# Three norm factors of a hybrid decoder step: 128x264 roots on GpSimd in place of a diagonal and a spreading matmul

## What was changed

For the post, ple and channel norms one matmul with a 128x128 matrix of ones writes the sum of every column to all partitions. VectorE scales these 128x264 values into the buffer `diag` and GpSimd takes the power -0.5 of them all into `r_t`. The diagonal, the spreading matmuls and the copy out of PSUM go for these three; the norm of `x` keeps the old way. The ple norm's factor 0.5 moves into the scaling (by 4.0 under the root).

```diff
+        def stat_everywhere(buf):
+            pe.matmul(ps_p[:, 0:R], ones[:, :], buf[:, :], start=True, stop=True).then_inc(s.sum_done, 1)
...
             def variance_sum():
                 pe.wait_ge(s.ln_centered, l + 1)
                 pe.wait_ge(s.ln_summed, 2 * l + 2)
-                stat_sum(l, ST_LN, acc[3 * l % 2])
-
-            def variance_bcast():
-                pe.wait_ge(s.stat_scaled, stat_at(l, ST_LN))
-                stat_bcast(l, ST_LN)
+                stat_everywhere(acc[3 * l % 2])
...
                 if T_OP + n == T_O + M_DONE + 1:
                     pe.wait_ge(s.sq_used, squares_at(l) + M_DONE)
-                    stat_sum(l, ST_M, acc[(3 * l + 1) % 2])
-            stat_bcast(l, ST_M)
+                    stat_everywhere(acc[(3 * l + 1) % 2])
...
             def sum_e():
                 pe.wait_ge(s.sq_used, squares_at(l) + E_DONE)
-                pe.wait_ge(s.bcast_read, spread_at(l, ST_M))
-                stat_sum(l, ST_E, acc[3 * l % 2])
+                pe.wait_ge(s.stat_scaled, stat_at(l, ST_M))
+                stat_everywhere(acc[3 * l % 2])
 
             three_tiles(l, T_T, S_T, in_b, lambda k: pe.wait_ge(s.h_ready, 4 * l + k // 4 + 1),
-                        {0: sum_e, 3: lambda: stat_bcast(l, ST_E)})
+                        {0: sum_e})
...
+        def stat_wide(l, k, by):
+            width = CONV if k == ST_LN else D_MODEL
+            dve.wait_ge(s.sum_done, stat_at(l, k))
+            v.tensor_scalar(diag[:, :], ps_p[:, 0:R], by / width, by * EPS, ALU.mult, ALU.add).then_inc(s.stat_scaled, 1)
...
-            stat_scale(l, ST_LN, CONV)
+            stat_wide(l, ST_LN, 1.0)
             lo(l, 13, 2)
-            stat_diag(l, ST_LN)
             ret_stats(l, 8)
             gate_in(3)
             lo(l, 13, 3)
-            dve.wait_ge(s.bcast_done, stat_at(l, ST_LN))
+            dve.wait_ge(s.stat_rs, stat_at(l, ST_LN))
             for half in range(2):
                 part = c_buf[:, 4 * half:4 * half + 4, :]
-                v.tensor_tensor(part, part, wide(ps_p[:, 0:R], [P, 4, R]), ALU.mult).then_inc(s.ln_scaled, 1)
+                v.tensor_tensor(part, part, wide(r_t[:, :], [P, 4, R]), ALU.mult).then_inc(s.ln_scaled, 1)
...
-            stat_scale(l, ST_M, D_MODEL)
-            stat_diag(l, ST_M)
-            stat_read(l, ST_M, r_t)
-            dve.wait_ge(s.bcast_read, spread_at(l, ST_M))
+            stat_wide(l, ST_M, 1.0)
+            dve.wait_ge(s.stat_rs, stat_at(l, ST_M))
...
-            stat_scale(l, ST_E, D_MODEL)
-            stat_diag(l, ST_E)
-            stat_read(l, ST_E, r_t, 0.5)
-            dve.wait_ge(s.bcast_read, spread_at(l, ST_E))
+            stat_wide(l, ST_E, 4.0)
+            dve.wait_ge(s.stat_rs, stat_at(l, ST_E))
...
         def root(l, k):
 
             pool.wait_ge(s.stat_scaled, stat_at(l, k))
-            nc.gpsimd.tensor_tensor(rs, st, minus_half, ALU.pow).then_inc(s.stat_rs, 1)
+            if k == ST_X:
+                nc.gpsimd.tensor_tensor(rs, st, minus_half, ALU.pow).then_inc(s.stat_rs, 1)
+            else:
+                nc.gpsimd.tensor_tensor(r_t[:, :], diag[:, :], minus_half[:, 0:1].to_broadcast([P, R]),
+                                        ALU.pow).then_inc(s.stat_rs, 1)
```

More of the change, by code:

```diff
@@ L328, in stat_at, with spread_at @@
         return 4 * l + k + 1
-    def spread_at(l, k):
-        return 3 * l + {ST_X: 1, ST_M: 2, ST_E: 3}[k]
+    def spread_at(l):
+        return l + 1
     def squares_at(l):
@@ L441, in stat_sum, with stat_bcast @@
             mm.then_inc(s.sum_done, 1)
-        def stat_bcast(l, k):
-            pe.wait_ge(s.diag_ready, stat_at(l, k))
+        def stat_everywhere(buf):
+            pe.matmul(ps_p[:, 0:R], ones[:, :], buf[:, :], start=True, stop=True).then_inc(s.sum_done, 1)
+        def stat_bcast(l):
+            pe.wait_ge(s.diag_ready, spread_at(l))
             pe.matmul(ps_p[:, 0:P], ones[:, :], diag[:, 0:P], start=True, stop=True)
@@ L550, in _ @@
                      k_wait=(lambda k: pe.wait_ge(s.xin_ready, KT * l + k + 1)) if j == 0 else None,
-                     among={4: sum_x, 14: lambda: stat_bcast(l,
-                             ST_X)} if j == 1 and l else {13: sum_x} if j == 1 else {})
+                     among={4: sum_x, 14: lambda: stat_bcast(l)} if j == 1 and l else {13: sum_x} if j == 1 else {})
                 if j == 1 and l == 0:
-                    stat_bcast(l, ST_X)
+                    stat_bcast(l)
             with pe.Fori(1, 4) as i:
@@ L573, in variance_sum @@
                 pe.wait_ge(s.ln_summed, 2 * l + 2)
-                stat_sum(l, ST_LN, acc[3 * l % 2])
-            def variance_bcast():
-                pe.wait_ge(s.stat_scaled, stat_at(l, ST_LN))
-                stat_bcast(l, ST_LN)
+                stat_everywhere(acc[3 * l % 2])
             among = {0: {15: lambda: ret_turn(l, 6)}, 1: {9: mean_over_channels},
-                     3: {1: variance_sum, 6: lambda: ret_sample_rows(l, 7)}, 4: {5: variance_bcast,
-                             15: lambda: ret_turn(l, 7)}}
+                     3: {1: variance_sum, 6: lambda: ret_sample_rows(l, 7)}, 4: {15: lambda: ret_turn(l, 7)}}
             for t in range(CT):
@@ L626, in _ @@
                     gemm(l, 2 * i + (T_T // 2 + j // 2), j % 2, 4 * i + (S_T + j), j, 0, KT, in_b)
-            pe.wait_ge(s.bcast_read, spread_at(l, ST_E))
+            pe.wait_ge(s.stat_scaled, stat_at(l, ST_E))
     @block.scalar
@@ L954, in stat_scale, with stat_diag @@
                             ALU.add).then_inc(s.stat_scaled, 1)
-        def stat_diag(l, k):
-            dve.wait_ge(s.stat_rs, stat_at(l, k))
+        def stat_wide(l, k, by):
+            width = CONV if k == ST_LN else D_MODEL
+            dve.wait_ge(s.sum_done, stat_at(l, k))
+            v.tensor_scalar(diag[:, :], ps_p[:, 0:R], by / width, by * EPS, ALU.mult, ALU.add).then_inc(s.stat_scaled, 1)
+        def stat_diag(l):
+            dve.wait_ge(s.stat_rs, stat_at(l, ST_X))
             v.tensor_scalar(diag[:, 0:P], ident, rs[:, 0:1], None, ALU.mult)
@@ L961, in stat_diag, with stat_read @@
                             ALU.mult).then_inc(s.diag_ready, 1)
-        def stat_read(l, k, dst, by=1.0):
-            dve.wait_ge(s.bcast_done, stat_at(l, k))
-            v.tensor_scalar(dst[:, :], ps_p[:, 0:R], by, None, ALU.mult).then_inc(s.bcast_read, 1)
+        def stat_read(l, dst):
+            dve.wait_ge(s.bcast_done, spread_at(l))
+            v.tensor_copy(dst[:, :], ps_p[:, 0:R]).then_inc(s.bcast_read, 1)
         def factors(l):
             at = 6 * l
-            dve.wait_ge(s.bcast_read, spread_at(l, ST_X))
+            dve.wait_ge(s.bcast_read, spread_at(l))
             v.tensor_tensor(r2, rs[:, 0:2], rs[:, 0:2], ALU.mult).then_inc(s.rfac_step, 1)
@@ L1197, in _ @@
             stat_scale(l, ST_X, D_MODEL)
-            stat_diag(l, ST_X)
-            stat_read(l, ST_X, r_x)
-            dve.wait_ge(s.bcast_read, spread_at(l, ST_X))
+            stat_diag(l)
+            stat_read(l, r_x)
+            dve.wait_ge(s.bcast_read, spread_at(l))
             for j in range(4):
```

## What the kernel has to compute

```python
def _rms_norm(x, g):
    y = x * lax.rsqrt(jnp.mean(x * x, axis=-1, keepdims=True) + EPS)
    return y * g

def _layer_norm(x, g, b):
    mu = jnp.mean(x, axis=-1, keepdims=True)
    var = jnp.mean(jnp.square(x - mu), axis=-1, keepdims=True)
    return (x - mu) * lax.rsqrt(var + EPS) * g + b

# in the mixer, group B:  c = silu(_layer_norm(conv(u), g_cn, b_cn)) @ w_pw2 + b_pw2
for i in range(DEPTH):                                   # DEPTH = 2
    hn = _rms_norm(x, g_pre[i])                          # norm "x"
    m, S, buf = _mixer(hn, ...)                          # holds the channel norm ("ln")
    h = x + _rms_norm(m, g_post[i])                      # post norm ("m")
    e = _rms_norm(p[i] @ w_ple[i], g_ple[i])             # ple norm ("e")
    x = h + jax.nn.sigmoid(h @ w_ple_gate[i]) * e
```

## Where the time went without the edit

| | |
|---|---|
| median of 3 runs | 1276.33 us (1274.4 to 1277.7) |
| span of the profiled execution | 1272.7 us |
| TensorE busy | 1218.1 us (96%) |
| VectorE busy | 919.9 us (72%) |
| ScalarE busy | 613.6 us (48%) |
| GpSimd busy | 136.4 us (11%) |
| granted TensorE clock, mean | 0.987 |
| 370 to 390 us, around the channel norm: TensorE busy, clock | 18.99 of 20 us, 0.91 |
| 530 to 550 us, around the post norm: TensorE busy, clock | 11.45 of 20 us, 0.74 |
| 556 to 576 us, around the ple norm: TensorE busy, clock | 20.00 of 20 us, 1.00 |

### Its profile

One profiled execution on the slowest core, in us unless ns is written; L12 is line 12 of the kernel. 1 busy time (PEld: TensorE's weight loads), 2 busy tenths in 40 slices (PEclk: granted clock), 3 DMA queues, 4 the chain that ended last, 5 costly groups with the idle time before them and its releaser, 6 DMA issues.

```text
span 1272.7 us, 25528 instructions
## 1 busy us (share of the span) xinstructions
PE 1218.1 (96%) x9814; PEld 1195.9 (94%) x9814; DVE 919.9 (72%) x1404; ACT 613.6 (48%) x952; POOL 136.4 (11%) x188
## 2 busy tenths in 40 slices
PE   5999999999999999889998999999999999997998
PEld 5999899999989999789998999999999999996998
DVE  6798898888976532477868879988889764326673
ACT  6342555555546444635544335555554554455341
POOL 0000011112100012401110000211111000123000
PEclk9999999999999999989999999999999999997999
DMA  7555654454543553515554565555544445533462
GB/s 266 189 211 189 191 198 170 180 198 174 211 148 141 202 194 118 182 69 197 198 196 170 199 204 193 182 194 191 192 167 167 154 176 186 182 117 132 152 224 89
DMA packets 42595, 225.71 MB, mean 177 GB/s; under 512 B 6176, under 2 KB 12320, under 8 KB 18976
## 3 DMA queue, kind: packets, MB, share of 16 engines
q1 hardware_dynamic: 28800, 201.47, 44.6%
q10 hardware_dynamic: 13728, 23.33, 5.5%
HBM read 210.97 MB, written 13.81 MB: 177 GB/s over the span
## 4 chain that ended last, share of the span: by engine, by line
PE 81%; DVE 9%; issue 4%; ACT 3%; POOL 1%; DMA 1%; ACTq 0%; POOLq 0%; DVEq 0%; SPq 0%
PE ps L424 24%; PE ps L425 23%; PE ps L426 23%; DVE wlo L940 3%; PE ps L487 2%; DVE acc L1247 1%; ACT whi L637 1%; PE ps L517 1%; PE ps L518 1%; PE ps L519 1%; DMA raw<-w_in 1%; DVE tmp L1025 1%; POOL acc L1416 1%; DVE c_buf L1025 1%; PE ps L479 0%
## 5 line engine op out<-in xcount | busy, mean ns | idle before, releaser
L424 PE MATMUL ps<-a_hi,whi 128*128 128x264 f32 x2112 | 612.7, 290 | 27.0 <-DVE wlo L940 13.7
L425 PE MATMUL ps<-a_lo,whi 128*128 128x264 f32 x2112 | 600.9, 285 | 0.0
L426 PE MATMUL ps<-a_hi,wlo 128*128 128x264 f32 x2112 | 600.4, 284 | 0.0
L940 DVE TENSOR_TENSOR wlo<-raw,whi 128x2048 fp32r<-128x2048 f32 x192 | 435.5, 2270 | 217.0 <-ACT whi L637 214.8
L424 PEld LDWEIGHTS ps<-a_hi,whi 128*128 128x128 f32 x2112 | 400.0, 189 | 39.0 <-issue 21.8
L637 ACT ACTIVATE whi<-raw 128x2048 fp32r<-128x2048 f32 (+1 forms) x188 | 351.4, 1873 | 150.2 <-DMA raw<-w_in 71.3
L425 PEld LDWEIGHTS ps<-a_lo,whi 128*128 128x128 f32 x2112 | 400.6, 190 | 0.1
L426 PEld LDWEIGHTS ps<-a_hi,wlo 128*128 128x128 f32 x2112 | 398.5, 189 | 0.0
L424 PE MATMUL ps<-b_hi,whi 128*128 128x264 f32 x672 | 191.1, 284 | 1.6 <-ACT tmp L899 1.6
L425 PE MATMUL ps<-b_lo,whi 128*128 128x264 f32 x672 | 190.4, 283 | 0.0
L426 PE MATMUL ps<-b_hi,wlo 128*128 128x264 f32 x672 | 190.3, 283 | 0.0
(11 more groups left out here) (186 smaller groups left out, 1196.3 us busy)
## 6 DMA issues: line engine op xcount, KB each, us to landing
raw<-w_in SPq DMA_DIRECT2D x112, 1024.0 KB, 4.9
raw<-w_out SPq DMA_DIRECT2D x32, 1024.0 KB, 4.8
raw<-w_gate SPq DMA_DIRECT2D x32, 1024.0 KB, 4.8
s_new<-s_ret ACTq DMA_DIRECT2D x16, 512.0 KB, 5.5
ss_out<-s_new ACTq DMA_DIRECT2D x16, 512.0 KB, 2.9
raw<-w_pw SPq DMA_DIRECT2D x8, 1024.0 KB, 4.8
raw<-w_ple SPq DMA_DIRECT2D x8, 512.0 KB, 3.6
x<-x_t SPq DMA_DIRECT2D x4, 528.0 KB, 9.4
```

Of the source, the lines that this page charges most:

```text
L424: pe.matmul(accum[bank][:, 0:R], whi[:, slot, w:w + P], hi, start=k == 0, stop=False)
L425: pe.matmul(accum[bank][:, 0:R], whi[:, slot, w:w + P], lo, start=False, stop=False)
L426: mm = pe.matmul(accum[bank][:, 0:R], wlo[:, slot, w:w + P], hi, start=False, stop=k == k_tiles - 1)
L940: v.tensor_tensor(wlo[:, slot, 0:cols], raw[:, slot % RAW, 0:cols], whi[:, slot, 0:cols].bitcast(F32), ALU.subtract).then_inc(s.lo_ready, 1)
```

## Timing with the edit

Run time went up by 17.6%.

The kernel became slower: 1501.61 us (median of 4 runs, 1500.73 to 1503.27) against 1277.01 us before (4 runs), ratio 1.176 with a 95% interval of 1.174 to 1.178. That is 224.6 us more, where 64.6 were forecast.

What follows compares the result with a forecast made beforehand. The prediction took TensorE to bound the kernel (busy 1218 of 1272.7 us). Post, channel and ple losses less TensorE's saving, 2 x (14.7 + 11.3 + 8.5 - 2.2) = 64.6 us, gave 1341 us, range 1267 to 1540.

Steps and rivals of the forecast that it cites:

- The new root lasts 19 us: GpSimd's power over 128x264 values: T = 19 us, an estimated third of the 57 us that growth with the columns gives.
- the straight line to 57 us: GpSimd's root, if all 0.65 us for three columns grows with columns: 264 x 0.217 = 57 us, kernel near 1565 us.
- The power is mostly fixed in price, and the kernel gets faster: Strongest opposing case: T = 1.5 us, nothing stalls, post norm gains 2.8 us a layer, TensorE 2.2: 1266 us; faster 0.25.
- Three norms hold TensorE, each by the root's length less what is hidden: Post, channel and ple norms: a slower root costs only where TensorE runs out of work; 14.7, 11.3, 8.5 us lost.
- At the post norm all but 4.3 us of the root counts as loss: TensorE waits for b_lo behind the post norm; each layer gains or loses T - 4.3, so 14.7 us lost.
- At the channel norm 7.7 us of the root are hidden: Last head's root queues behind the new root on GpSimd; T up to about 7.7 us is hidden, 11.3 lost.
- At the ple norm 10.5 us of the root are hidden: Weights wait in the ring some 4.5 us past first use at 566.8; T up to 10.5 hidden, 8.5 us lost.
- TensorE saves 2.2 us a layer by the spreadings that go: About 1 us per spreading behind the channel and ple sums, 2.2 us a layer with the shorter sums.

## Review

### Why the prediction was wrong: the root was sized at 19 us and took 42

The main cause of the slowdown is the power -0.5 on GpSimd over 264 columns: 42.46 us, six times in the kernel, with TensorE idle behind each for 36 to 48 us. With a product in its place, and everything else as changed, the instruction took 0.63 us and the kernel 1259.6 us, 18 us below the time before, where the changed kernel took 1501.6. So the power is not only the main cause but more than all of the loss. The forecast had the mechanism and the direction right and one term of its sum far too small: it expected 64.6 us of loss where 224.6 came, and 141 of the 160 us between them are the length of the root. That 1501.6 us lies inside its range of 1267 to 1540 us owes to the width of the range.

Point by point:

- *The new root lasts 19 us.* This is the step that failed. The forecast saw that the power of 3 columns costs 0.65 us more than a product, drew the straight line to 57 us, and then took a third of it "as a loop amortises part of it". No row showed any amortising. Measured were 0.86 us for 3 columns, 21.43 for 132 and 42.46 for 264: a straight line with 0.4 us fixed and 0.159 us a column. So three quarters of the line to 57 us came, and not a third. The forecast's sum gives 1569 us at 57 (it says near 1565), 67 us above the measured time; at 19 us it was 160 below. That line was too steep because it laid all of the 0.65 us on the columns: three columns at 0.159 are 0.48 of it, and the other 0.17 is fixed.
- *The power is mostly fixed in price, and the kernel gets faster.* This was the forecast's strongest way to the other side, with a root of 1.5 us; by its sum the kernel gains with a root of less than 6.5 us (it says near 6). The root of 42.46 us rules it out, and so does the power over half the columns, which took 21.43 us: only some 0.4 us are fixed.
- *Three norms hold TensorE, each by the root's length less what is hidden.* This held. With 42.45 us in place of 19 the forecast's own sum, 2 x (38.2 + 34.8 + 32.0 - 2.2), gives 205.6 us of loss; 224.6 were measured. With the post norm put back alone 78.7 us came back, and the other two waits kept their size. The remaining 19 us are mostly the hidden parts, which the forecast had too large by about 1.5, 3.3 and 4.1 us a layer (post, channel and ple norm, mean of the two layers).
- *At the post norm all but 4.3 us of the root counts as loss.* Right to about one and a half. The 4.3 are the 4.8 us that the old way took from the end of the sum's scaling to the first use of the factors, less 0.5 for the new scaling (the forecast writes 4.9, which counts from the scaling's start and would give 4.4). That time grew by 38.2 us a layer as the sum has it. TensorE's wait, 48.1 us, is longer than before by 39.6: before, TensorE waited 5.6 us for `b_lo` and spent 2.9 us on the wait for the diagonal and the spreading. Most of the rest is that the first two VectorE steps behind the root now meet two late additions on GpSimd (1.79 and 1.68 us where they took 1.26; with the product in place of the power they took 1.78 and 1.69).
- *At the channel norm 7.7 us of the root are hidden, until TensorE comes to turn the last head's rows.* Too large by about 4 us in the first layer and 2 in the second, where the wait is 37.2 us and not 38.8. In the first layer TensorE came to the turn 8.9 us after the root began. In the kernel before it was 11.3 us (from the scaled sum at 373.7 to the turn at 385.4, less 0.4 for the longer scaling). About 1 us of the difference is the spreading that used to stand ahead of the turn and was gone. Most of the rest is the clock: between 370 and 378 us the granted clock was 0.81 and then 0.77 in the kernel before, and 1.00 in the changed one. The last head's root behind the new root took 4.0 us instead of 2.2. GpSimd's timeline in the first layer shows it:

```profile
375.33 42.45 POOL L1422 TENSOR_TENSOR r_t<-diag,small 128x264 f32<-128x264 f32 x1 [26.44 <-DVE diag L957]
417.75 0.19 POOL L1432 TENSOR_TENSOR small<-small 128x3 f32<-128x3 f32 x1
418.02 1.11 POOL L1434 TENSOR_TENSOR small<-small 128x3 f32<-128x3 f32 x1
419.20 1.75 POOL L1436 TENSOR_TENSOR small<-small 128x3 f32<-128x3 f32 x1
...
421.57 0.20 POOL L1442 TENSOR_TENSOR small<-small 128x3 f32<-128x3 f32 x1
```

  and TensorE's, with the last product before the standstill and the turn after it:

```profile
383.90 0.28 PE L426 MATMUL ps<-a_hi,wlo 128*128 128x264 f32 x1
422.99 0.48 PE L502 MATMUL ps<-cst,og 128*128 128x128 f32 x1 [38.81 <-ACT og L748]
...
423.81 0.59 PE L424 MATMUL ps<-a_hi,whi 128*128 128x264 f32 x1
424.20 0.42 PE L425 MATMUL ps<-a_lo,whi 128*128 128x264 f32 x1
424.42 0.42 PE L426 MATMUL ps<-a_hi,wlo 128*128 128x264 f32 x1
```

- *At the ple norm 10.5 us of the root are hidden.* Too large by 4 us. The forecast let prepared weights keep TensorE busy for another 4.5 us behind the first use of the factors. They did: TensorE stood only 10.9 us after the root began. But 4.5 us of VectorE work (the products with the factors, the first gate, the low part of the next weights) follow the root before TensorE can go on, and the forecast's sum has no term for them; so 6.5 us were hidden.
- *TensorE saves 2.2 us a layer by the spreadings that go.* With the product in place of the power TensorE was busy for 6.5 us less in all, thus 3.2 a layer. The changed kernel gave this back and more: it was busy for 9.8 us longer than the one with the product. The granted clock stood at its lower level when TensorE restarted; in the first layer the products behind the channel norm and the ple norm came later by about 4.7 us together for it (an estimate from the rows of their starts), and two such layers make up most of the 9.8. Behind the post norm both kernels restart at the lower level (0.50 at 625 to 629 us, and 0.52 at 540 to 545 us with the product). Busy time by stretch in the changed kernel (us, PE, PEld, DVE, ACT, POOL, granted clock, DMA share, GB/s):

```profile
390.00:410.00 20.00, 0.00 (x0) 0.00 (x0) 0.00 (x0) 0.00 (x0) 20.00 (x1) 0.50 0.00 0
...
640.00:660.00 20.00, 11.71 (x97) 11.50 (x95) 0.69 (x2) 4.28 (x4) 19.23 (x1) 0.86 0.15 53
660.00:680.00 20.00, 0.00 (x0) 0.00 (x0) 0.00 (x0) 0.00 (x0) 20.00 (x1) 0.50 0.00 0
680.00:700.00 20.00, 12.30 (x85) 12.30 (x86) 13.45 (x15) 6.93 (x11) 5.93 (x4) 0.70 0.31 109
```

In the idle stretches the granted clock is 0.50, the lower of the two levels (1.2 GHz), and the first products after them start 0.22 us apart, where those before the standstill start 0.12 us apart.

### What to carry to other kernels

Before a small GpSimd operation is widened, take its price per column from the trace (its time less that of a plain operation of the same shape, over the columns) and take the straight line as the forecast until a row shows otherwise; a discount that no row shows is a guess. From one narrow shape the line is an upper end, since part of the difference is fixed (here 57 us by the line, 42 measured); two widths tell the fixed part from the price per column. Keep a costly function in the form with the fewest columns, one value per partition: here 264 factors cost 0.86 us as 128x3 and 42.46 us as 128x264, and a diagonal and a spreading matmul to get them to all partitions cost far less than that: the whole change without the power was worth 18 us in the kernel, about 3 us for each of six norms. When an engine that was idle for most of the time gets a long instruction, look for what queues behind it in its program order: at the channel norm TensorE waited for the last head's root, which took 2 us in the kernel before, and not for the norm's own factors.

### What the hardware showed that was not expected

The power costs 0.159 us a column, against (0.627 - 0.20) / 261 = 0.0016 us for the product (0.20 us is a product of 128x3 in the timelines), about a hundred times as much, and equally for 64 and for 128 partitions. The Trainium skill's "GPSIMD Engine Reference", section "Elementwise — side-by-side cycle accounting", states about 2.6 cycles per element for a two-input addition; as an estimate from that page and its 1.2 GHz, 264 columns take 0.57 us. The trace is near it for the product (0.63 us) and above it for the addition (0.84 us in the mean), while the power at 42.46 us is far from it.

The root's length hardly depends on what VectorE does: 42.45 to 42.48 us in all six, with VectorE's two-input subtractions of 128x2048 beside the root of the channel norm at 2.29 us, their length of before, and VectorE all but idle beside the root of the post norm. Yet beside two GpSimd additions a VectorE product and a VectorE addition of 128x1056 took 1.79 and 1.68 us in place of 1.25, and the last head's 128x3 root, which partly overlaps VectorE's scaling of `c_buf`, took 1.75 us in place of 0.85. The Trainium skill's "SBUF — State Buffer", section "Who interferes with whom", states that a VectorE instruction with two SBUF inputs contends with a GpSimd instruction that reads SBUF; the additions and the small root agree, and the long root shows no such contention. Why it doesn't is not shown.
